# Taking matmul units in pairs that alternate between two banks, in a two-block transformer kernel

**Profiler page.** One profiled execution on the slowest core, in us unless ns is written; L12 is line 12 of the kernel. 1 busy time (PEld: TensorE's weight loads), 2 busy tenths in 40 slices (PEclk: granted clock), 3 DMA queues, 4 the chain that ended last, 5 costly groups with the idle time before them and its releaser, 6 DMA issues.

```text
span 2579.7 us, 32845 instructions
## 1 busy us (share of the span) xinstructions
PE 2562.6 (99%) x11707; PEld 2062.5 (80%) x11707; DVE 1506.0 (58%) x2084; ACT 841.2 (33%) x1157; POOL 1517.0 (59%) x1820
## 2 busy tenths in 40 slices
PE   8999999999999999999999999999999999999999
PEld 7767778888888887778888888888777888888887
DVE  7766774487474737856583442754773548344275
ACT  5444442233222343354321111134335432111112
POOL 7634446666666755555565655765454557565576
PEclk9999999999999999999999999999999999999999
DMA  5311113222222332222222222222222222222223
GB/s 208 115 66 49 60 56 131 98 82 98 103 93 98 114 105 82 78 86 82 106 98 98 98 98 95 89 109 105 82 69 96 82 106 96 100 98 96 92 90 129
DMA packets 36830, 247.44 MB, mean 96 GB/s; under 512 B 4465, under 2 KB 4849, under 8 KB 7793
## 3 DMA queue, kind: packets, MB, share of 16 engines
q1 hardware_dynamic: 34704, 238.57, 25.8%
q10 hardware_dynamic: 2016, 7.35, 0.8%
HBM read 243.81 MB, written 2.10 MB: 95 GB/s over the span
## 4 chain that ended last, share of the span: by engine, by line
PE 31%; POOL 30%; issue 22%; DVE 0%; POOLq 0%; DMA 0%; ACT 0%; DVEq 0%; SPq 0%; ACTq 0%
POOL w_lo L372 30%; PE bank L826 7%; PE bank L828 7%; PE bank L827 7%; PE both L828 3%; PE both L826 3%; PE both L827 3%; PE bank L1275 0%; PE both L1251 0%; PE bank L1236 0%; PE bank L1237 0%; PE bank L1235 0%; PE bank L861 0%; DMA raw<-stream 0%; POOLq L410 0%
## 5 line engine op out<-in xcount | busy, mean ns | idle before, releaser
L372 POOL TENSOR_TENSOR w_lo<-raw,w_hi 128x256 fp32r<-128x256 f32 x1784 | 1494.7, 870 | 965.9 <-ACT w_hi L429 965.5
L429 ACT ACTIVATE w_hi<-raw 128x1024 fp32r<-128x1024 f32 x446 | 468.8, 1056 | 971.3 <-PE bank L828 466.7
L826 PE MATMUL bank<-a_hi,w_hi 128*128 128x512 f32 x1440 | 584.7, 406 | 0.0
L828 PE MATMUL bank<-a_hi,w_lo 128*128 128x512 f32 x1440 | 562.2, 390 | 0.0
L827 PE MATMUL bank<-a_lo,w_hi 128*128 128x512 f32 x1440 | 561.1, 390 | 0.0
L826 PEld LDWEIGHTS bank<-a_hi,w_hi 128*128 128x128 f32 x1440 | 270.5, 188 | 66.3 <-issue 12.9
L828 PEld LDWEIGHTS bank<-a_hi,w_lo 128*128 128x128 f32 x1440 | 270.2, 188 | 58.1
L827 PEld LDWEIGHTS bank<-a_lo,w_hi 128*128 128x128 f32 x1440 | 270.8, 188 | 56.7 <-issue 5.0
L826 PE MATMUL bank<-y_hi,w_hi 128*128 128x512 f32 x696 | 272.4, 391 | 0.0
L828 PE MATMUL bank<-y_hi,w_lo 128*128 128x512 f32 x696 | 270.9, 389 | 0.0
L827 PE MATMUL bank<-y_lo,w_hi 128*128 128x512 f32 x696 | 270.8, 389 | 0.0
(11 more groups left out here) (340 smaller groups left out, 3306.4 us busy)
## 6 DMA issues: line engine op xcount, KB each, us to landing
raw<-stream SPq DMA_DIRECT2D x223, 1024.0 KB, 4.8
h<-xT SPq DMA_DIRECT2D x8, 256.0 KB, 6.1
h<-xT ACTq DMA_DIRECT2D x1, 2048.0 KB, 8.4
outT<-h SPq DMA_DIRECT2D x8, 256.0 KB, 2.3
h<-decay ACTq DMA_DIRECT2D x1, 1024.0 KB, 4.8
h<-rope ACTq DMA_DIRECT2D x1, 1024.0 KB, 9.5
prob<-pT ACTq DMA_DIRECT2D x2, 512.0 KB, 4.4
par<-par ACTq DMA_DIRECT2D x2, 408.0 KB, 3.7
```

The lines of the kernel that those rows point to most:

```text
L372: pool.tensor_tensor(w_lo[:, s, part], raw[:, s, part], w_hi[:, s, part], ALU.subtract).then_inc(lo_done, 1)
L429: act.activation(w_hi[:, s, cols], raw[:, s, cols], ACT.Copy).then_inc(hi_done, 1)
L826: pe.matmul(dst, w_hi[:, s, cols], rhs_hi(k), start=start and k == 0, stop=False)
L828: ins = pe.matmul(dst, w_lo[:, s, cols], rhs_hi(k), start=False, stop=stop and k == nk - 1)
```

**Timings so far.**

- median of 3 runs: 2581.37 us (2581.27 to 2581.93)
- the profiled execution's own time: 2581.5 us
- span in its profile: 2579.7 us
- PE (matmul) busy: 2562.6 us, 99%
- PEld (weight load, beside PE) busy: 2062.5 us, 80%
- VectorE busy: 1506.0 us, 58%
- ScalarE busy: 841.2 us, 33%
- GpSimd busy: 1517.0 us, 59%
- granted TensorE clock: 1.0

**Reference program.**

```python
def first_block(x, ...):                       # attention, retention, and then:
    ...
    x = x + (gate_a * y_a + gate_b * y_b) @ w_mix_out[layer]
    h = rms_norm(x, norm_ffn_w[layer])
    u = causal_dwconv(h @ w_ffn_up[layer], ffn_conv_w[layer], ffn_conv_b[layer])
    u_gate, u_val = jnp.split(u, 2, axis=-1)
    x = x + (jax.nn.silu(u_gate) * u_val) @ w_ffn_down[layer]
    return rms_norm(x, norm_final_w)

def second_block(x, p, ...):
    h = x
    for i in range(DEPTH_2):                   # 2 layers
        ...                                    # pooling, convolution, attention
        h = h + merged @ w_o[i]
        m = rms_norm_2(h, norm_mlp_g[i])
        h = h + jnp.square(jax.nn.relu(m @ w_up[i])) @ w_down[i]
        e = rms_norm_2(h, norm_ple_g[i])
        h = h + jax.nn.sigmoid(e @ w_ple_gate[i]) * (p[i] @ w_ple_proj[i])
    return h
```

**Patch.**

`singles` no longer calls `unit` for each unit in turn. It takes units j and j+1 together: for each tile k, the three products of unit j into its bank, then the three of unit j+1 into another bank. Both units report to `unit_done` after the last product of the pair, and the sum of squares of a `normed` stage stands behind the first pair. Units that `together` takes, and stages that call `unit` themselves, are as before; where an odd number is left, the last unit is alone. In the last stage of a layer `read` counts, as before, the operand tiles that the last unit has read.

```diff
--- before.py
+++ after.py
@@ -1157,9 +1157,22 @@
             def singles(u0, n, rhs, nk=8, first=None, lags=(), normed=False, ways=0, late=0, read=None):
                 if ways:
                     together(u0, ways, late, rhs, nk, first, lags)
-                for j in range(ways, n):
-                    unit(u0, j, lags[j] if j < len(lags) else 4, [bank4(j)], rhs, nk,
-                         first if j == 0 else None, read=read if j == n - 1 else None)
+                hi, lo = rhs
+                for j in range(ways, n, 2):
+                    pair = range(j, min(j + 2, n))
+                    ins = [None, None]
+                    for k in range(nk):
+                        for e, i in enumerate(pair):
+                            if k == 0:
+                                pe.wait_ge(lo_done, u0 * LO_PARTS + (i + 1) * LO_PARTS)
+                                pe.wait_ge(evac, u0 + (i + 5 - (lags[i] if i < len(lags) else 4)))
+                            s, cols = conv_unit_slot(i)
+                            if read is not None and i == n - 1 and 0 < k:
+                                ins[e].then_inc(read, 1)
+                            ins[e] = product(bank4(i), (s, cols.start), hi, lo, nk,
+                                             first if i == 0 else None, ks=[k])
+                    for e, i in enumerate(pair):
+                        ins[e].then_inc(unit_done, 1)
                     if j == 0 and normed:
                         square_sum()
 
```

**Estimate beforehand.** TensorE was taken to set the time, busy 2562.6 of 2579.7 us. Stalls at stage ends of 15, 8, 6, 4 and 3 us summed to 36 us: slower, 2617 us, range 2599 to 2632 us, chance of slower 0.88.

**Effect.** Run time went up by 1.8%.

| | before | after |
|---|---|---|
| median of 4 runs | 2581.47 us (2581.27 to 2581.93) | 2626.86 us (2626.14 to 2628.35) |
| span in the profile | 2579.7 us | 2624.6 us |
| PE busy | 2562.6 us | 2575.5 us |
| mean granted TensorE clock | 1.0 | 0.994 |

The ratio is 1.0177, with a 95% interval of 1.0164 to 1.0189: the change makes the kernel 45.4 us slower. The span grows by 44.9 us, with the same number of instructions on every engine.

The account below looks back on a forecast made before the run.

Parts of the forecast that it names:

- the two largest terms: Stalls at the fourth unit behind the sum of squares, 15 us, and at unit 4 after three interleaved units, 8 us.
- the sum: All forecast stalls at the ends of stages added together: 36 us, giving 2617 us.
- Main cause: A pair frees two slots at once and needs both weights nearly at its start; not hidden at ends of stages.
- Alternating banks costs and brings nothing: In these stages, matmuls start every 0.227 us, also where the bank changes between units; alternation by itself was expected to change nothing.
- The other side: Alternating banks shortens each start by about 7 of 227 ns over some 5,300 matmuls: about 2580 us; faster 0.05, same 0.07.
- Steady state hidden: Inside stages, a pair's second weight is ready after 8.1 us and needed after 11.5, so no stall.
- fourth unit behind the root: After the sum of squares, the fourth unit's w_hi and w_lo come late: about 5 us stall, three times, 15.
- pair behind three interleaved units: After three interleaved units, unit 4 starts with unit 3, 2 us after its slot came free: 2.6 us, three times, 8.
- from the MLP to the PLE units: Short PLE units feed the gate units; by the same two late-weight costs about 3 us, twice: 6.
- between the layers: At the layer change, the next operand waits behind the sigmoid of the last pair: 4 us.
- last outputs: At the kernel's end, the last two outputs arrive together: 3 us.
- The order on ScalarE at the norms: ScalarE waits for the sum of squares, now behind the first pair, and makes the fourth unit's w_hi only after it.

**Why the prediction was right, and what its sum left out.**

The prediction was slower, 2617 us (2599 to 2632), and 2626.9 us was measured. The waits were sized well in total, 36 us against 35.4, which is partly luck: the two largest terms were 1 us too high each, one wait of 1.5 us had no term, and one term of 6 us had the wrong reason. And the sum left out what TensorE's clock does behind a wait.

**Main cause.** A pair needs two weights nearly at once where the kernel had one more unit's time, 5.4 us, to make the second, and it reports two units nearly at once, each as its own last product ends, 0.7 us apart. Inside a stage that is hidden. Where stages meet it is not: the waits add up to about 35 us, 3 of them behind TensorE's last matmul, and TensorE runs at half clock behind five of them, which costs another 11 us. With pairs only at these places, 20 against 109, the kernel took 2626.5 us, the whole loss; with 48 pairs only in the inside of the MLPs it took 2582.5 us, a ratio of 1.0004 (0.9995 to 1.0014) to the kernel before.

**Alternating banks costs and brings nothing: right.** It was argued from the interval between starts at a change of bank, and it held: 0.23 us after the change too, and the kernel with 48 pairs inside the MLPs shows no difference. The other side, that alternation would shorten each start by 7 ns, did not occur: over the 2304 matmuls of these 48 pairs it would have saved 16 us.

**Steady state hidden: right.** The forecast was that the second weight of a pair is ready 8.1 us after its slot came free, and needed after 11.5. In the middle of the first MLP after the change ScalarE starts on two weights at 1508.16, as their slots come free, and GpSimd's eight parts are done at 1514.9; the second weight's first matmul starts at 1520.2, 5.3 us later. TensorE has no wait from 1372 to 1700 us. GpSimd's row:

```profile
1509.30 5.61 POOL L372 TENSOR_TENSOR w_lo<-raw,w_hi 128x256 fp32r<-128x256 f32 x8 [5.27 <-ACT w_hi L429]
```

The terms, each taken from the trace after the change as the interval between two starts less the usual 0.23 us (the last outputs: the time from TensorE's last start to the end, 8.8 us, less the 5.8 us of before):

| place | forecast, us | wait, us | half clock behind it, us |
|---|---|---|---|
| fourth unit behind the root, three times | 15 | 5.8 + 4.1 + 4.1 = 14.0 | 2.8 + 1.7 + 1.7 |
| pair behind three interleaved units, three times | 8 | 2.2 + 2.2 + 2.6 = 7.0 | 1.7 |
| last operand tile of the third FFN down stage | none | 1.5 | |
| from the MLP to the PLE units, twice | 6 | 2 x 3.1 = 6.1 | |
| between the layers | 4 | 3.8 | 2.7 |
| last outputs | 3 | 3.0 | |
| sum | 36 | 35.4 | 10.6 |

The half clock is the time that TensorE worked inside a stretch at clock 0.50 (5.7 + 3.4 + 3.4 + 5.4 + 3.4 = 21.3 us), of which half is lost. Together that is 46 us; about 1 us comes back behind the change of layers, where the kernel before had a wait of its own. The span grew by 44.9 us.

The first norm's wait is the longest because a further small operation and a table load, 1.8 us together, stand between the root and the weight there.

**The step that failed is the sum.** It added waits as if TensorE went on afterwards at the same speed. The trace shows a granted clock of 0.50 behind five of the waits, of 2.2 to 5.8 us, and starts 0.43 us apart in it. With 56 matmuls that nobody reads put into the three waits at the norms, and the waits left as they are, the stretches there went, and the kernel took 2620.5 us, 6.3 us less; the table has 6.2 for them. That the two agree so well is partly luck: the trace puts 5.6 us to these places, and in it the stretch behind the wait at 650 us was missing as well. The Trainium skill, "TensorE: Matmul & The Clock Gate", section "Terms", puts the penalty of such stretches at the time spent in them times the share of the clock withheld. By that entry the five stretches of 23.9 us cost 12 us as an estimate; the trace agrees, with 10.6 us, as 2.6 us of them lay in the waits themselves.

**The order on ScalarE at the norms: right.** The forecast was that the fourth unit's high part stands behind the square root, which stands behind a sum of squares that now comes a pair late. With that high part moved ahead of the root, and nothing else changed, the kernel took 2611.6 us, 15.3 us less. The 20 us that the table would give back were not reached: in the FFN the sixth unit's high part then stood behind the SiLU, where TensorE waited 2.4 us, and 1.4 us more at the pairs behind; each MLP kept 0.6 us between starts.

**Behind three interleaved units: right.** With the unit there taken alone, the waits of 2.2 us went from two of the three stages, and the kernel took 2621.8 us, 5.0 us less. What had been missed there is the third stage: its units are a quarter shorter, and its last operand tile comes 1.5 us too late. VectorE, which gets a gate and a value tile together, takes up the first of the up units ahead of that stage 10.4 us after their start instead of 5.6, and cannot make that up, as it takes some 11.2 us for each two of them and TensorE 10.9. So the last pairs are not enough of a reason: with the last four up units taken one by one, and the earlier pairs kept, the tile was still 1.4 us late; with pairs at these four and not before them there was no such wait.

**From the MLP to the PLE units: the size right, the reason wrong.** It was to be a late weight. The trace has the second PLE unit wait for VectorE's residual addition (`DVE h L1890`, 1.8 us): the last two outputs of the MLP come together, and the addition for the last, which frees the bank, stands behind the addition and the norm's four operations for the one before, 4.7 us. The late weight is not to be seen: GpSimd's run of 24 parts from 1705.1 us on, 0.82 us each, has the first gate pair's second weight done at about 1718.3 us (an estimate), and its first matmul, pushed back by the other wait, starts at 1720.3 us. The pairs ahead of the last one matter too: from the MLP's end to the PLE units the change lost 3.4 us against the kernel before, and as much with only the last two units as a pair; with these two one by one and the pairs ahead of them kept it was still 2.5 us, and with the last twelve one by one nothing. Where the units at the edges of stages went one by one, the wait of 3.8 us at the change of layers was gone, and the end came 5.8 us behind TensorE's last start, as before. No run took one of these three places by itself, and the chain at each rests on the trace alone.

**What to carry to other kernels.**

Taking two units of a pipeline together saves nothing where the engine is already fed without gaps, and it takes one unit's time of slack from everything that feeds it and everything behind it; here all of the cost stood where stages meet, and none in the steady state. Follow each in-order engine through such a place: an instruction that waits (a root behind a sum) delays all the work that stands behind it in the program, and moving one instruction ahead of it gave back a third of the loss here, 15.3 of 45.4 us. When a change adds waits on TensorE, look at the granted clock behind them and add what is lost there: here 10.6 us on 35.

**What the runs showed of the hardware that was not expected.**

Waits of like length were not all followed by half clock. In the kernel with the change the two waits of 2.43 us between starts, at 650 and 784 us, differ: behind the first the clock was 0.50 for 3.4 us, behind the second it stayed. With the high part moved ahead of the root it was the other way round, at 645 and 778 us. The waits of 2.8 to 3.1 us between starts in the third FFN down stage were followed by half clock in two of the six kernels that have one. Waits of 4.0 us and more between starts, 14 in five kernels and all behind the first operand's, were followed by half clock each time, for 3.4 or 6.8 us.
